# Six routing pieces instead of three, and the first picks woven with the second head's routing

## The chip, the cores and the metric

One Trainium2 core (of eight on the chip) runs the whole program in one launch. The time is that of the device in microseconds, the median of three runs: 1623.06 us (1621.56 to 1623.54). Everything is float32.

## The reference

A two-layer decoder trunk over 256 tokens of 1024 channels, batch 1. Each layer is a mixer with a residual and then a PEER retrieval with a residual; a last RMSNorm ends it.

- Layer 0's mixer: one input projection to 5120 columns, a gated MLP that mixes positions inside chunks of 128 and a retention of four heads with a state carried over the chunks, one output projection. Layer 1's mixer: latent attention of 8 heads with low-rank queries and keys.
- PEER, for each token: 8 retrieval heads. A query of 256 per head is split in two halves, each is scored against 128 keys, the 16 best of each side are taken, the 16 best of their 256 pairwise sums name 16 experts out of 128 x 128. The gates are the softmax of the 16 sums. Every expert is one row `u` and one row `v` of 1024 numbers:

```python
act = gelu(einsum('td,thkd->thk', xb, u_tab[eb]))
out = einsum('thk,thkd->td', gates * act, v_tab[eb])
```

So each token needs 128 rows of `u` and of `v`, 8 KB per expert, and those rows differ for every token.

## The kernel before

**Units and passes.** A unit u = 0 to 3 is a layer and a block of 128 tokens (layer 0 block 0, layer 0 block 1, layer 1 block 0, layer 1 block 1). Tokens lie on the 128 partitions. A unit has a mixer (`mixer0`, `mixer1`), a routing (`route`) and a pass over its 128 picks (8 heads x 16). A pick is one gather of `u` and `v` rows for all 128 tokens, 1 MB, issued by GpSimd (L455) into one of ten slots of `rows`. Two picks are a group, two groups a pair; a pass has 64 groups, 32 pairs.

**A group of picks** (`group_of_picks` on each engine): VectorE takes the dot product of each landed `u` with `h` (L1410); it adds the picks of the group before that are its own to `x` (`add_row`, L1391); ScalarE takes gelu of the two dots (L1028); VectorE multiplies with the gates (`pick_w`, L1421); ScalarE makes a diagonal matrix of the weight for each pick of TensorE's (L1035); TensorE multiplies it with the `v` row into PSUM (`moe`, L807). `te_picks_of(u, g)` says how many of the four picks of pair g are TensorE's; the rest are VectorE's. A slot is free for the gather ten picks later once its pick is multiplied or added, and GpSimd issues strictly in order.

**Weaving.** Each engine has its own written order. `interleave` runs all of unit 0's mixer and routing, then the four passes, and puts the mixer and routing of unit u + 1 (`stages_of`), and the rest of unit u's own routing (`rest_of`), as stages between the groups of pass u. A stage says `yield g`, its time in pairs; `Stages.run(g)` runs all with a time up to g. Before, stages were run only after every odd group. `ROUTE_AT` (18, 20) is the pair at which the next unit's routing begins.

**Steps of routing.** The heads are routed two at a time (unit 0: head 0, head 1, then pairs of heads), on VectorE, in three bursts, each its own stage: `best_of_sides` (16 best of each side, in two rounds of eight), `best_pairs` (16 best sums), `name_experts` (indices by one-hot products). ScalarE takes the exponential of the gates (`take_exp`), VectorE normalises them (`normalise_gates`). `EARLY_STEPS` says how many steps come in the pass before (for unit 0: before any picks), `step_at` when each begins. For unit 0, heads 0 and 1 are routed before the first group; head 0's first eight experts are named early, so that eight gathers can go. TensorE's queries of heads 2 to 7, their scores and the retention's states, and ScalarE's copies of them, also stand before the first group.

**Weights.** SyncE loads chunks of 1 MB (two per product of a projection) into a ring of five slots (three are used for unit 1), each when the product that used the slot is done (`wait_chunk_used`). The two last chunks of each layer stay for the next unit.

## Time and profile before

| | |
|---|---|
| median of three runs | 1623.06 us |
| the profiled execution | 1623.96 us, its span 1622.2 us |
| TensorE busy | 1306.2 us (81%) |
| VectorE busy | 1108.9 us (68%) |
| ScalarE busy | 373.7 us (23%) |
| GpSimd busy | 618.8 us (38%) |
| bytes through DMA | 654.40 MB, mean 403 GB/s |
| mean granted clock of TensorE | 0.918 of full speed |

A busy share is an average over the whole span. The rate of DMA is given for 40 slices of 40.6 us. In a line of the timeline, what stands in brackets is the idle time of the engine ahead of the instruction and what ended it. Pass u = 0 begins at about 148 us, the passes of u = 1, 2 and 3 at about 558, 927 and 1290.

### The profile page before, as it was taken

The page shows a single profiled execution, that of the slowest core. Times are in us where ns is not written, and L with a number is a line of the kernel's source. Part 1 is how long each engine was busy: PE and PEld are TensorE (multiplying, and loading weights), DVE is VectorE, ACT ScalarE, POOL GpSimd, SP SyncE. Part 2 cuts the span into 40 slices and gives each one's busy share as a digit, 9 for nine tenths or more (in the row PEclk, how much of TensorE's full clock was granted, in tenths as well). Part 3 has the DMA queues.
Part 4 walks back from the last instruction along what each step waited for, and adds up shares of the span by engine and source line. Part 5 has one row for each costly group of instructions (what it writes and reads, how often), then busy time and mean ns, then how long its engine had stood idle before and what let it go on. Part 6 is the DMA issues. An engine that isn't in the chain of part 4 may idle for free. (4 is left out here: it accounts for less than half of the span.)

```text
span 1622.2 us, 11637 instructions
## 1 busy us (share of the span) xinstructions
PE 1306.2 (81%) x3212; PEld 592.6 (37%) x3212; DVE 1108.9 (68%) x2635; ACT 373.7 (23%) x971; POOL 618.8 (38%) x528
## 2 busy tenths in 40 slices
PE   8998999577997687878798696889798776777766
PEld 3454344133443243433343242444344222222222
DVE  1116966795576786778648786778658786868665
ACT  0203231211222223132222222232222222122111
POOL 1002333334333444334333444335434445453551
PEclk9999999789997898999999898999999888898888
DMA  9967999999999999999999999999999999999995
GB/s 377 422 258 299 364 421 421 421 422 421 421 420 422 422 421 421 419 422 421 420 422 409 408 420 421 421 391 411 422 421 392 422 421 422 406 416 399 412 421 243
DMA packets 91600, 654.40 MB, mean 403 GB/s; under 512 B 10432, under 2 KB 10576, under 8 KB 13712
## 3 DMA queue, kind: packets, MB, share of 16 engines
q0 software_dynamic: 74400, 538.75, 80.5%
q1 hardware_dynamic: 17136, 114.92, 17.2%
q8 instruction: 25, 0.41, 0.1%
q14 instruction: 39, 0.32, 0.0%
HBM read 652.58 MB, written 1.05 MB: 403 GB/s over the span
## 5 line engine op out<-in xcount | busy, mean ns | idle before, releaser
L807 PE MATMUL moe<-rows,diag 128*128 128x512 f32 x1628 | 845.7, 673 | 279.1 <-ACT diag L1035 279.0
L455 POOL DMA_INDIRECT rows<-in_peer_uv,experts x512 | 611.9, 1195 | 961.8 <-PE moe L807 670.4
L1410 DVE CUSTOM_DVE_ANT_0 rows<-rows,h 128x1024 f32<-128x1024 f32 x512 | 620.7, 1225 | 316.5 <-DMA rows<-in_peer_uv,experts 314.4
L807 PEld LDWEIGHTS moe<-rows,diag 128*128 128x128 f32 x1628 | 336.4, 214 | 761.7 <-issue 375.4
L1028 ACT ACTIVATE gelus<-dots 128x2 f32<-128x2 f32 x256 | 52.1, 204 | 944.6 <-DVE dots L1410 944.4
L498 PE MATMUL ring<-w_ring,work 128*128 128x512 f32 x560 | 250.4, 598 | 10.3 <-DMA w_ring<-in_hy_w_in 3.8
L1035 ACT ACTIVATE diag<-ident,pick_w 128x128 f32<-128x128 f32 x407 | 146.9, 396 | 151.7 <-DVE pick_w L1421 148.0
L498 PEld LDWEIGHTS ring<-w_ring,work 128*128 128x128 f32 x560 | 105.0, 191 | 142.8 <-issue 125.3
L1391 DVE SCALAR_TENSOR_TENSOR x<-rows,pick_w,x 128x1024 f32<-128x1024 f32 x105 | 134.6, 1282 | 0.0
L498 PE MATMUL ring<-rows,work 128*128 128x512 f32 x192 | 86.4, 607 | 3.1 <-DMA rows<-in_hy_w_in 3.1
L1421 DVE TENSOR_TENSOR pick_w<-gelus,gates 128x2 f32<-128x2 f32 x256 | 40.9, 160 | 68.0 <-issue 49.3
L498 PEld LDWEIGHTS ring<-rows,work 128*128 128x128 f32 x192 | 36.9, 195 | 47.9 <-issue 46.7
L1410 DVE DVE_READ_ACCUMULATOR2_ANT dots<- 128x1 f32 x512 | 42.4, 83 | 0.0
L1028 ACT ACT_TABLE_LOAD x28 | 35.9, 1283 | 0.5
L819 ACT ACTIVATE work<-ring 128x512 f32<-128x512 f32 (+2 forms) x53 | 29.1, 578 | 14.6 <-PE ring L482 13.7
L819 ACT ACTIVATE qry<-ring 128x512 f32<-128x512 f32 (+1 forms) x34 | 19.1, 562 | 46.9 <-PE ring L729 25.2
L1345 DVE TENSOR_TENSOR route_work<-route_work,top_f 128x512 f32<-128x512 f32 (+2 forms) x36 | 22.8, 634 | 1.2
L1343 DVE TENSOR_TENSOR route_work<-side_f,iota 128x512 f32<-128x512 f32 (+2 forms) x36 | 22.8, 633 | 1.2
L1348 DVE TENSOR_REDUCE side_e<-route_work 128x32 f32<-128x512 f32 (+2 forms) x36 | 22.6, 627 | 1.2
L1095 DVE TENSOR_TENSOR x<-ring,x 128x512 f32<-128x512 f32 x8 | 5.3, 688 | 25.7 <-PE ring L498 25.6
L1010 ACT ACT_TABLE_LOAD x16 | 20.5, 1283 | 0.3
L1155 DVE TENSOR_TENSOR work<-ring,decay 128x512 f32<-128x512 f32 x2 | 1.4, 692 | 27.4 <-PE ring L538 27.4
(128 smaller groups left out, 653.1 us busy)
## 6 DMA issues: line engine op xcount, KB each, us to landing
w_ring<-in_hy_w_in SPq DMA_DIRECT2D x25, 1024.0 KB, 13.6
w_ring<-in_peer_w_q SPq DMA_DIRECT2D x22, 1024.0 KB, 9.6
rows<-in_hy_w_in SPq DMA_DIRECT2D x15, 1024.0 KB, 26.7
w_ring<-in_hy_w_out SPq DMA_DIRECT2D x11, 1024.0 KB, 14.3
rows<-in_peer_uv,experts POOLq DMA_INDIRECT x512, 17.5
w_ring<-in_mla_w_out SPq DMA_DIRECT2D x8, 1024.0 KB, 16.9
rows<-in_peer_w_q SPq DMA_DIRECT2D x6, 1024.0 KB, 5.3
w_ring<-in_mla_w_down SPq DMA_DIRECT2D x8, 704.0 KB, 12.9
```

The costliest lines, as they stand in the source:

```text
L455: pool.indirect_dma_start(rows[:, slot, :], None, a["peer_uv"], bass.IndirectOffsetOnAxis(experts[:, u % 2, p:p + 1], 0)).then_inc(rows_la ...
L498: mm = nc.tensor.matmul(bank, act[:, k % KD * P:(k % KD + 1) * P], w[:, k % 4, :], start=k == first, stop=k == last, skip_group_check=True)
L807: last = nc.tensor.matmul(moe[:, c * BANK:(c + 1) * BANK], diag[:, group % 2, k, :], rows[:, slot, D + c * BANK:D + (c + 1) * BANK], start ...
L819: nc.scalar.activation(dst, bank[0:parts, 0:width], func).then_inc(evac_of(u, name), 1)
L1028: nc.scalar.activation(gelus[:, group % 2, :], dots[:, group % 2, :], ACT.Gelu).then_inc(gelus_set, 1)
L1035: nc.scalar.mul(diag[:, group % 2, k, :], ident[:], pick_w[:, group % 2, k:k + 1]).then_inc(diag_set, 1)
L1343: step_done(nc.vector.tensor_tensor(hot, side_f[:, s, 0:np_].unsqueeze(2).broadcast_to([P, np_, TOPK]), iota[:].unsqueeze(1).broadcast_to( ...
L1345: step_done(nc.vector.tensor_tensor(hot_key.rearrange("p (m k) j -> p m k j", m=n), hot.rearrange("p (m k) j -> p m k j", m=n), keys[:, :, ...
L1348: step_done(nc.vector.tensor_reduce(side_e[:, s, 0:np_], hot_key, AX, ALU.add))
L1391: nc.vector.scalar_tensor_tensor(out=part, in0=rows[:, slot, D:2 * D], scalar=pick_w[:, group % 2, k:k + 1], in1=part, op0=ALU.mult, op1=A ...
L1410: last = nc.vector.tensor_tensor_reduce(out=rows[:, slot, 0:D], in0=rows[:, slot, 0:D], in1=h[:], scale=1.0, scalar=0.0, op0=ALU.mult, op1 ...
L1421: nc.vector.tensor_tensor(pick_w[:, group % 2, :], gelus[:, group % 2, :], gates[:, u % 2, g * GROUP:(g + 1) * GROUP], ALU.mult).then_inc( ...
```

## The change

1. A step is cut in six stages in place of three: `first_of_sides`, `rest_of_sides`, `first_of_pairs`, `rest_of_pairs`, `name_side` of side 0, `name_side` of side 1 with `name_experts`. The instructions of a step are the same and in the same order. `route_times` gives the six times and those of the exponential and of the normalising. Stages now run after every group, at (g - 1) / 2.
2. The times: an early step's pieces lie half a pair apart (3 pairs in all, as before). In unit 0, head 1 starts at -0.5 with a piece every quarter, step 2 at 2 with a piece every half pair, steps 3 and 4 at 7 and 13 with a piece a pair (before: 1, 7 and 12, a burst a pair). In the others, step 1 stays at 1 (half pairs), steps 2 and 3 begin at 6 and 13, a piece a pair (before 9 and 16, a burst a pair).
3. `EARLY_STEPS` of unit 0 is 1: only head 0 is routed before the first group. On TensorE and ScalarE the queries of heads 6 and 7, the scores of heads 4 to 7 and the states stand between the first groups: at -0.5 (ScalarE 0), 0.5 and 1.
4. `DELAY`: the mixer and routing of unit 1 run one pair later in pass 0.
5. `routes_at`, and by it TensorE's share of the picks, follows the new times: 86, 108, 108 picks in passes 0 to 2 as before, 111 in pass 3 where it was 105. In passes 1 and 2, pairs 7, 9, 11, 13, 15 and 17 have four, where 9, 10, 11 and 16, 17, 18 had.

```diff
@@ -48,7 +48,11 @@
 
 
 ROUTE_AT = (18, 20)
-EARLY_STEPS = (2, 1, 1, 1)
+EARLY_STEPS = (1, 1, 1, 1)
+
+LATE_TIMES = (((-0.5, 0.25), (2, 0.5), (7, 1), (13, 1)), ((1, 0.5), (6, 1), (13, 1)))
+
+DELAY = (1, 0, 0, 0)
 
 
 def steps_of(u):
@@ -71,19 +75,24 @@
     return u % BLOCKS
 
 
-def step_at(u, i):
+def route_times(u, i):
+
 
     early = EARLY_STEPS[u]
     if i < early:
-        return ROUTE_AT[layer_of(u)] + 5 + 3 * i
-    return (1, 7, 12)[i - early] if u == 0 else (1, 9, 16)[i - early]
+        at, gap = ROUTE_AT[layer_of(u)] + 5 + 3 * i, 0.5
+    else:
+        at, gap = LATE_TIMES[u > 0][i - early]
+    return [at + k * gap for k in range(6)] + [at + 3 * gap + 0.5, at + max(6 * gap, 3 * gap + 1)]
 
 
 def routes_at(u, g):
 
-    late = [step_at(u, i) for i in range(EARLY_STEPS[u], len(steps_of(u)))]
-    early = [step_at(u + 1, i) for i in range(EARLY_STEPS[u + 1])] if u + 1 < UNITS else []
-    return any(at <= g < at + 3 for at in late + early)
+    late = [route_times(u, i) for i in range(EARLY_STEPS[u], len(steps_of(u)))]
+    early = [route_times(u + 1, i) for i in range(EARLY_STEPS[u + 1])] if u + 1 < UNITS else []
+    early = [[t + DELAY[u] for t in times] for times in early]
+    spread = [int(t) == g for times in late + early for t in times[:6]]
+    return sum(spread) > 1 or any(spread) and (u == UNITS - 1 or g % 2 == 1)
 
 
 def te_picks_of(u, g):
@@ -148,9 +157,8 @@
             rest.run(-1)
         for g in range(GROUPS):
             group_of_picks(u, g)
-            if g % 2:
-                rest.run(g // 2)
-                after.run(g // 2)
+            rest.run((g - 1) / 2)
+            after.run((g - 1) / 2 - DELAY[u])
         rest.run(ALL)
         after.run(ALL)
 
@@ -701,7 +709,8 @@
                     wait_evac(pe, u, "oT0", "oT1")
                     project(u, f"out{i}", oT, KD)
 
-            def route(u):
+            def route(u, rest=False):
+
                 lay = layer_of(u)
                 at_group = ROUTE_AT[lay]
 
@@ -731,7 +740,7 @@
                                                 start=k == 0, stop=k == KD - 1, skip_group_check=True)
                     return last
 
-                if u == 0:
+                if u == 0 and not rest:
 
                     yield at_group
                     wait_evac(pe, u, "fT0")
@@ -754,9 +763,13 @@
                     queries(3)
                     scores(2)
                     query_transposes(3)
+                elif u == 0:
+                    yield -0.5
                     queries(4)
                     scores(3)
+                    yield 0.5
                     query_transposes(4)
+                    yield 1
                     scores(4)
 
                     for i in range(2):
@@ -810,7 +823,7 @@
                                                 skip_group_check=True)
                     last.then_inc(te_used, 1)
 
-            interleave(stages_of, lambda u: iter(()), group_of_picks)
+            interleave(stages_of, lambda u: route(u, True) if u == 0 else iter(()), group_of_picks)
 
         @block.scalar
         def _(act):
...
@@ -998,7 +1014,7 @@
                     yield at_group + 7
                     scores(3)
                     for i in range(EARLY_STEPS[u]):
-                        yield step_at(u, i) + 3
+                        yield route_times(u, i)[6]
                         take_exp(u, i)
 
             def take_exp(u, i):
@@ -1010,8 +1026,10 @@
                 nc.scalar.activation(part, part, ACT.Exp, scale=rs[:, u % 2, 1:2]).then_inc(exp_set, 1)
 
             def rest_of_route(u):
+                if u == 0:
+                    yield from route(u, True)
                 for i in range(EARLY_STEPS[u], len(steps_of(u))):
-                    yield step_at(u, i) + 3
+                    yield route_times(u, i)[6]
                     take_exp(u, i)
 
             def stages_of(u):
@@ -1250,11 +1268,6 @@
                     last = nc.vector.match_replace(rest[:, j, :], out_v[:, j, 0:8], values[:, j, :], LOWEST)
                 step_done(last)
 
-            def best16(values, rest, out_v, out_i):
-                best8(values, out_v, out_i, 0)
-                without_best8(values, rest, out_v)
-                step_done(best8(rest[:, 0:values.shape[1], :], out_v, out_i, 8))
-
             def route(u):
                 b, lay = block_of(u), layer_of(u)
                 if u == 0:
@@ -1262,9 +1275,17 @@
                     scale_blocks(u, "fT1", hT[:, 512:1024], G_FFN[0] + 4)
                     mean_squares([x[:, b, :]], junk0)
                     for i in range(EARLY_STEPS[u]):
-                        best_of_sides(u, i)
-                        best_pairs(u, i)
-                        name_experts(u, i, 8 if i == 0 else 0)
+                        first_of_sides(u, i)
+                        rest_of_sides(u, i)
+                        first_of_pairs(u, i)
+
+                        parts = ((0, TOPK // 2), (TOPK // 2, TOPK)) if i == 0 else ((0, TOPK),)
+                        for k0, k1 in parts:
+                            if k1 == TOPK:
+                                rest_of_pairs(u, i)
+                            for side in range(2):
+                                name_side(u, i, side, k0, k1)
+                            name_experts(u, i, k0, k1)
                         if i == 0:
                             take_ffn_rs(u)
                             take_h(u)
@@ -1277,75 +1298,97 @@
                     yield from route_steps(u, range(EARLY_STEPS[u]))
 
             def rest_of_route(u):
-                if u == 0:
-                    yield -1
-                    normalise_gates(u, 1)
                 yield from route_steps(u, range(EARLY_STEPS[u], len(steps_of(u))))
 
             def route_steps(u, which):
                 for i in which:
-                    yield step_at(u, i)
-                    best_of_sides(u, i)
-                    yield step_at(u, i) + 1
-                    best_pairs(u, i)
-                    yield step_at(u, i) + 2
+                    at = route_times(u, i)
+                    yield at[0]
+                    first_of_sides(u, i)
+                    yield at[1]
+                    rest_of_sides(u, i)
+                    yield at[2]
+                    first_of_pairs(u, i)
+                    yield at[3]
+                    rest_of_pairs(u, i)
+                    yield at[4]
+                    name_side(u, i, 0)
+                    yield at[5]
+                    name_side(u, i, 1)
                     name_experts(u, i)
-                    yield step_at(u, i) + 4
+                    yield at[7]
                     normalise_gates(u, i)
 
-            def best_of_sides(u, i):
+            def sides_of(u, i):
+                h0, h1 = steps_of(u)[i]
+                return (t.rearrange("p (j k) -> p j k", k=NKEYS)
+                        for t in (qry[:, h0 * 2 * P:h1 * 2 * P], sc_rest[:, 0:(h1 - h0) * 2 * P]))
+
+            def first_of_sides(u, i):
 
                 wait_evac(dve, u, f"sc{i}")
-                lay = layer_of(u)
+                sides, rest = sides_of(u, i)
+                best8(sides, top_v, top_i, 0)
+                without_best8(sides, rest, top_v)
+
+            def rest_of_sides(u, i):
+
+                _, rest = sides_of(u, i)
+                n = rest.shape[1]
+                step_done(best8(rest, top_v, top_i, 8))
+                step_done(nc.vector.tensor_copy(top_f[:, 0:n, :], top_i[:, 0:n, :]))
+
+            def pairs_of(u, i):
                 h0, h1 = steps_of(u)[i]
-                n = 2 * (h1 - h0)
-                sides = qry[:, h0 * 2 * P:h1 * 2 * P].rearrange("p (j k) -> p j k", k=NKEYS)
-                best16(sides, sc_rest.rearrange("p (j k) -> p j k", k=NKEYS), top_v, top_i)
-                step_done(nc.vector.tensor_copy(top_f[:, 0:n, :], top_i[:, 0:n, :]))
-
-            def best_pairs(u, i):
-
-                lay = layer_of(u)
+                n = h1 - h0
+                return (t.rearrange("p (m k) -> p m k", m=n) for t in (cand[:, 0:n * 256], qry[:, h0 * 2 * P:h1 * 2 * P]))
+
+            def first_of_pairs(u, i):
+
                 h0, h1 = steps_of(u)[i]
                 n = h1 - h0
                 pair = top_v[:, 0:2 * n, :].rearrange("p (m s) k -> p m s k", s=2)
-                pairs = cand[:, 0:n * 256].rearrange("p (m k) -> p m k", m=n)
+                pairs, rest = pairs_of(u, i)
                 step_done(nc.vector.tensor_tensor(pairs.rearrange("p m (i j) -> p m i j", i=TOPK),
                                                   pair[:, :, 0, :].unsqueeze(3).broadcast_to([P, n, TOPK, TOPK]),
                                                   pair[:, :, 1, :].unsqueeze(2).broadcast_to([P, n, TOPK, TOPK]), ALU.add))
-                cand_rest = qry[:, h0 * 2 * P:h1 * 2 * P].rearrange("p (m k) -> p m k", m=n)
-                if u == 0 and i == 0:
-
-                    step_done(best8(pairs, best_v, best_i, 0))
-                    without_best8(pairs, cand_rest, best_v)
-                    name_experts(u, i, 0, 8)
-                    step_done(best8(cand_rest, best_v, best_i, 8))
-                else:
-                    best16(pairs, cand_rest, best_v, best_i)
+                step_done(best8(pairs, best_v, best_i, 0))
+                without_best8(pairs, rest, best_v)
+
+            def rest_of_pairs(u, i):
+
+                h0, h1 = steps_of(u)[i]
+                n = h1 - h0
+                _, rest = pairs_of(u, i)
+                step_done(best8(rest, best_v, best_i, 8))
                 nc.vector.tensor_tensor(logits[:, h0:h1, :], best_v[:, 0:n, :], best_v[:, 0:n, 0:1].broadcast_to([P, n, TOPK]),
                                         ALU.subtract).then_inc(logits_set, 1)
 
-            def name_experts(u, i, k0=0, k1=TOPK):
-
-
-                lay = layer_of(u)
+            def name_side(u, i, s, k0=0, k1=TOPK):
+
                 h0, h1 = steps_of(u)[i]
                 n = h1 - h0
                 each = k1 - k0
                 np_ = n * each
-                flat = best_i[:, 0:n, k0:k1].rearrange("p m k -> p (m k)")
-                nc.vector.tensor_scalar(side_u[:, 0, 0:np_], flat, 4, None, ALU.logical_shift_right)
-                step_done(nc.vector.tensor_scalar(side_u[:, 1, 0:np_], flat, TOPK - 1, None, ALU.bitwise_and))
-                step_done(nc.vector.tensor_copy(side_f[:, :, 0:np_], side_u[:, :, 0:np_]))
+                if s == 0:
+                    flat = best_i[:, 0:n, k0:k1].rearrange("p m k -> p (m k)")
+                    nc.vector.tensor_scalar(side_u[:, 0, 0:np_], flat, 4, None, ALU.logical_shift_right)
+                    step_done(nc.vector.tensor_scalar(side_u[:, 1, 0:np_], flat, TOPK - 1, None, ALU.bitwise_and))
+                    step_done(nc.vector.tensor_copy(side_f[:, :, 0:np_], side_u[:, :, 0:np_]))
                 keys = top_f[:, 0:2 * n, :].rearrange("p (m s) k -> p m s k", s=2)
                 hot, hot_key = (t[:, 0:np_ * TOPK].rearrange("p (j k) -> p j k", k=TOPK) for t in (ones, found))
-                for s in range(2):
-                    step_done(nc.vector.tensor_tensor(hot, side_f[:, s, 0:np_].unsqueeze(2).broadcast_to([P, np_, TOPK]),
-                                                      iota[:].unsqueeze(1).broadcast_to([P, np_, TOPK]), ALU.is_equal))
-                    step_done(nc.vector.tensor_tensor(hot_key.rearrange("p (m k) j -> p m k j", m=n),
-                                                      hot.rearrange("p (m k) j -> p m k j", m=n),
-                                                      keys[:, :, s, :].unsqueeze(2).broadcast_to([P, n, each, TOPK]), ALU.mult))
-                    step_done(nc.vector.tensor_reduce(side_e[:, s, 0:np_], hot_key, AX, ALU.add))
+                step_done(nc.vector.tensor_tensor(hot, side_f[:, s, 0:np_].unsqueeze(2).broadcast_to([P, np_, TOPK]),
+                                                  iota[:].unsqueeze(1).broadcast_to([P, np_, TOPK]), ALU.is_equal))
+                step_done(nc.vector.tensor_tensor(hot_key.rearrange("p (m k) j -> p m k j", m=n),
+                                                  hot.rearrange("p (m k) j -> p m k j", m=n),
+                                                  keys[:, :, s, :].unsqueeze(2).broadcast_to([P, n, each, TOPK]), ALU.mult))
+                step_done(nc.vector.tensor_reduce(side_e[:, s, 0:np_], hot_key, AX, ALU.add))
+
+            def name_experts(u, i, k0=0, k1=TOPK):
+
+                lay = layer_of(u)
+                h0, h1 = steps_of(u)[i]
+                np_ = (h1 - h0) * (k1 - k0)
                 step_done(nc.vector.scalar_tensor_tensor(out=side_f[:, 0, 0:np_], in0=side_e[:, 0, 0:np_], scalar=float(NKEYS),
                                                          in1=side_e[:, 1, 0:np_], op0=ALU.mult, op1=ALU.add))
                 named = nc.vector.tensor_scalar(experts[:, u % 2, h0 * TOPK + k0:(h1 - 1) * TOPK + k1], side_f[:, 0, 0:np_],
```

## Rows read from the trace of the kernel before

**Rows 1.** The page, part 2: rate of DMA in 40 equal slices, and its bytes.

```profile
GB/s 377 422 258 299 364 421 421 421 422 421 421 420 422 422 421 421 419 422 421 420 422 409 408 420 421 421 391 411 422 421 392 422 421 422 406 416 399 412 421 243
DMA packets 91600, 654.40 MB, mean 403 GB/s; under 512 B 10432, under 2 KB 10576, under 8 KB 13712
```

**Rows 2.** Table of stretches; columns: stretch, busy us by engine, clock, DMA share, GB/s

```profile
80.00:110.00 30.00, 30.00 (x87) 14.95 (x86) 3.64 (x7) 1.90 (x4) 0.00 (x0) 1.00 0.54 208
...
126.00:150.00 24.00, 22.36 (x70) 11.17 (x70) 22.04 (x88) 7.19 (x13) 9.48 (x10) 1.00 0.67 269
150.00:180.00 30.00, 25.61 (x80) 13.25 (x79) 17.81 (x57) 12.31 (x27) 5.45 (x6) 0.94 0.79 305
180.00:230.00 50.00, 46.95 (x114) 20.25 (x113) 42.72 (x89) 13.69 (x28) 20.27 (x17) 1.00 1.01 423
...
1600.00:1622.00 22.00, 12.09 (x22) 4.58 (x20) 12.75 (x20) 3.59 (x9) 0.00 (x0) 0.81 0.23 96
```

**Rows 3.** The same table, five later stretches.

```profile
860.00:910.00 50.00, 36.91 (x95) 16.47 (x93) 42.38 (x117) 13.48 (x35) 20.60 (x19) 0.97 0.99 400
1070.00:1110.00 40.00, 35.18 (x120) 18.19 (x120) 29.26 (x56) 16.58 (x43) 19.00 (x14) 0.96 0.97 381
1220.00:1240.00 20.00, 20.00 (x66) 10.37 (x65) 17.50 (x64) 6.12 (x17) 8.70 (x8) 1.00 0.93 362
1400.00:1430.00 30.00, 24.06 (x50) 9.46 (x48) 25.80 (x60) 7.78 (x19) 15.39 (x14) 0.94 0.99 390
1470.00:1510.00 40.00, 30.42 (x60) 12.63 (x59) 33.20 (x75) 9.48 (x25) 18.19 (x16) 0.84 0.97 388
```

**Rows 4.** Instructions of VectorE in order of time: start us, length, engine, line, operation.

```profile
137.41 0.49 DVE L1242 MAX8 top_v<-qry 128x8 f32<-128x128 f32 x2
...
159.60 0.16 DVE L1421 TENSOR_TENSOR pick_w<-gelus,gates 128x2 f32<-128x2 f32 x1 [8.70 <-ACT gelus L1028]
```

**Rows 5.** The same for ScalarE, same stretch.

```profile
145.67 0.59 ACT L819 ACTIVATE work<-ring 128x512 f32<-128x512 f32 x1
...
158.06 1.28 ACT L1028 ACT_TABLE_LOAD   x1
```

**Rows 6.** The same for GpSimd's gathers.

```profile
163.39 1.11 POOL L455 DMA_INDIRECT rows<-in_peer_uv,experts  x1 [16.19 <-PE moe L807]
...
185.50 1.75 POOL L455 DMA_INDIRECT rows<-in_peer_uv,experts  x1 [3.91 <-DVE x L1391]
```

**Rows 7.** The same for TensorE.

```profile
145.43 7.03 PE L498 MATMUL ring<-w_ring,work 128*128 128x512 f32 x16
...
155.52 1.89 PE L766 MATMUL ring<-work 128*128 128x256 f32 x8
...
169.08 7.11 PE L498 MATMUL ring<-w_ring,work 128*128 128x512 f32 x16 [0.84 <-issue]
176.02 3.60 PE L807 MATMUL moe<-rows,diag 128*128 128x512 f32 x8
179.45 7.03 PE L498 MATMUL ring<-w_ring,work 128*128 128x512 f32 x16
```

**Rows 8.** VectorE in order of time, the pass u = 3, pairs 9 to 11.

```profile
1388.98 0.86 DVE L1242 MAX8 top_v<-qry 128x8 f32<-128x128 f32 x4
...
1394.41 1.22 DVE L1410 CUSTOM_DVE_ANT_0 rows<-rows,h 128x1024 f32<-128x1024 f32 x1
...
1399.98 0.68 DVE L1313 TENSOR_TENSOR route_work<-top_v 128x512 f32<-128x512 f32 x1
...
1410.57 0.17 DVE L1337 TENSOR_SCALAR side_u<-best_i 128x32 uint32<-128x32 uint32 x1
```

**Rows 9.** GpSimd's gathers by their line: time to landing.

```profile
DMA to landing us min/median/max: 5.6/17.5/33.4
```

**Rows 10.** TensorE in order of time, scores of the last mixer.

```profile
1066.44 0.59 PE L672 MATMUL ring<-work 128*128 128x256 f32 x2
...
1076.38 4.13 PE L807 MATMUL moe<-rows,diag 128*128 128x512 f32 x9
```

9 lines of the change are left out of this document (6 added, 3 removed).

## The prediction

> **What bounds the kernel now.** I read the page first, its traffic before its busy shares. 654.4 MB pass through the DMA engines, and in most slices at 419 to 422 GB/s [rows 1]. At 422 GB/s, the level of the full slices, the bytes alone take 654.4 / 0.422 = 1551 us of a span of 1622.2 us. No engine comes near that: TensorE has 1306 us of work, VectorE 1109. Every instruction of the change keeps the bytes as they are, so the change can only move the 71 us in which the engines of DMA were short of work. I call 422 GB/s less the rate of a stretch, over 422, times its length, the stretch's loss.
>
> Next, the table of stretches, to place the 71 us. 80 to 110 us loses 15.2 (weights wait for the first mixer's products), 126 to 150 loses 8.7 (nothing to gather until the first experts are named at 132), 150 to 180 loses (422-305)/422 x 30 = 8.3, and the end, 1600 to 1622, 17.0 [rows 2]; the first 40 us lose 4.3 (the first figure of the rate line of [rows 1]). Later, five short stretches: 860 to 910 loses 2.6, 1070 to 1110 3.9, 1220 to 1240 2.8, 1400 to 1430 2.3, 1470 to 1510 3.2, together 14.8 [rows 3]. Sum 68.3, so the list is nearly complete. The first mixer, the naming of the first eight experts and the tail are not touched. What the change can win or lose is 8.3 + 14.8 = 23.1 us, and whatever new losses it makes.
>
> **Part 1, the start.** Before: VectorE begins head 1 at 137.4 and ends the dots of group 0 at 159.60 - 8.70 = 150.9, but its pick_w comes only at 159.6, because it waits those 8.7 us for ScalarE's gelu [rows 4]. Less two dots of 1.2 and some 1.2 for two sets of gates, head 1 is 9.9 us. ScalarE was held by the copies of the last queries and states until 158.06, then loaded a table, 1.28 [rows 5]. GpSimd stood still for 16.19 us, from 147.2 to 163.4, with all ten slots taken [rows 6].
>
> After: group 0 stands ahead of head 1 and of the queries of heads 6 and 7. Step by step, by before's durations:
> - ScalarE is through with its copies for heads 4 and 5 at 145.67 + 0.59 = 146.3 [rows 5], table 1.3, gelu 0.2, VectorE's pick_w 148.0, diag and two TensorE picks at 1.8 us each (8 matmuls in 3.60 us, [rows 7]): 152. GpSimd's gather 10 goes at 150.4, 13 us sooner.
> - TensorE then does queries(4), 7.0, and scores(3), 1.0 [rows 7]: until 160. Group 1's one TensorE pick waits behind them, as does ScalarE in its copies, so group 2's gelu is at 160.7. Gathers 12, 13, 14 at 161.8, 163.1, 164.3.
> - Group 3: pick_w 167.7, TensorE pick until 170, then scores(4) and states 2.6 (the states alone 1.89, [rows 7]), transposes of the second mixer 1.0, and ScalarE its copies, the exponential of head 1 with a table (1.6), the mixer's scaling 2.2: until 177. The mixer's first product in4 (7.0, [rows 7]) needs that and ends at 183.4; group 4's picks stand behind it. Gathers 15, 16, 17 at 167.7, 170.2, 174.5, the eighteenth slot's successor at 185.3.
> - VectorE's head 1 now falls between its waits. These are in my schedule about 6 us (141.5 to 147.8), 1 (group 2) and 4.5 (group 4), in sum 11.5, against 8.7 before in the first alone. It is no gain and no large loss.
>
> DMA's side: 18 rows of 2.485 us (128 x 8 KB = 1.049 MB at 422 GB/s) are 44.7 us. The first go out at 133, the first weights at 183.4, so until 185.3 the loss is 7 (126 to 133) + 52.3 - 44.7 = 14.6. Before, it is 8.7 + 8.3 = 17.0 [rows 2]. Gain 2.4, which I round down to 2.3. The group later for the mixer is what keeps this small: before, SyncE was let go at 169.08 + 7.11 = 176.2 by in4 and at 186.5 by in5 [rows 7]; now it is 7 us later with the first and about 10 with the second. Bounds: if the copies and in4 overlap with the picks better than I queued them, 7 of the 8.3 go; if rows and weights run dry between 188 and 200, where VectorE (about 15 us for a pair of groups with routing and rotary), TensorE and DMA (9.94 for rows + 5 for a product's two weights) are level, it costs 3 more. I take +2.3 (from -3 to +7).
>
> **Part 2, thin pieces where pieces were thick (u = 3, steps 2 and 3; u = 1, 2 too).** A step of two heads costs three bursts of 5.0 to 5.4 us, one per pair of groups: in u = 3 the pair with a burst takes 1399.98 - 1388.98 = 11.0 and 1410.57 - 1399.98 = 10.6 us, of which 5.57 are the two groups [rows 8]. DMA brings four rows in 9.94. Three such pairs lose 2.6 us at least and their coarse releases more: 5.5 us in the two steps. After, the same 15.8 us lie in six pieces, one a pair: 5.57 + 2.65 = 8.2 < 9.94, VectorE always ahead. The additional TensorE picks of u = 3 (111 for 105, counted from the plan) are 6 x 1.8 = 11 us of an engine that then has four picks, 7.1 to 10, in 9.94: hidden; if the throttled clock pushed them over, it would cost 0.1 x 6. I take 5.2 of 5.5 (from 3 to 5.5). In u = 1, 2 the same steps lost nothing except in part 4.
>
> **Part 3, same density, finer (step 0 of u = 2 and 3, at 860 to 910 and 1220 to 1240).** Six pieces in three pairs: a pair is still 10.9 against 9.94, so 2.8 us of deficit build up, which is one row of ten. A landing takes 17.5 us in the median, 7 rows in flight [rows 9], so one row fewer need not show; the loss before comes from bursts that hold 2 or 3 more slots for 5 us. Of 5.4 us I take half, 2.7 (from 0 to 5.4). u = 1's step 0 and every step 1 lost nothing before and gain nothing.
>
> **Part 4, attention beside routing (1070 to 1110).** TensorE here does the moe picks up to 1066.4 and then scores of eight heads, 32 products of 0.6 to 0.7, without a break until 1076.4 [rows 10]; four rows of slots stay taken. That stays. Before it, a pair with 4 picks is now one with 3 (1.8 us less of TensorE) and 2.65 us of VectorE go; behind it, pieces at pairs 13, 14, 15 are new, beside ScalarE's exponentials of pair 13. I take +1 (from -2 to +3.9).
>
> **Other edits at nothing.** The order of head 0 is the same instructions in one line. Half steps need no instruction. The DELAY of u = 0 moves u = 1's early step to pair 24 to 26.5, its first rows are wanted at pair 29.5: hidden with 3 pairs to spare, and if not, one pair, 10 us. In the passes experts are named at pairs 3.5 (4.5 in u = 0), 11 (12) and 18, and asked for, ten slots ahead of their group, at 5.5, 13.5 and 21.5. Only head 1 has no spare: named after group 3 at 169.5, its first gather is let go at 170.2; each microsecond of delay there is one of the start.
>
> GpSimd's issue is 0.94 us and, beside a VectorE add, 1.75 [rows 6]. The Trainium skill, "SBUF — State Buffer", section "Who interferes with whom", says that VectorE's copies, casts and tensor_scalar in their 2-port mode, and its two-input instructions against GpSimd's reads, hold the shared port pair and that GpSimd is then fully blocked. By that rule pieces in every group meet more gathers than thick ones did; the wait is that of one instruction (0.2 to 0.7 us, [rows 8]), and the sum would be the same as long as rows are in flight, but up to 8 x 0.7 = 6 us worse in the start, where none is. The longer issues of the trace agree with the rule, and where gathers queue up behind others it did not show in the rate.
>
> **Sum.** 2.3 + 5.2 + 2.7 + 1 = 11.2. The profiled execution took 1623.96 (span 1622.2 and 1.76 around it): 1612.8. The median shown is 0.9 lower: **1612**.
>
> **Rivals.**
> - A: the smoothing at equal density gives nothing and the start neither (parts 1, 3, 4 at 0): only 5.2 remain, 1618. For it: the pair's work of 10.9 stays above 9.94 and the DMA engines were 99% busy there even at 400 GB/s [rows 3], so part of that loss may be slow packets rather than lack of work. Against: gaps of GpSimd of 6 to 7 us at every burst.
> - B: full recovery, parts at their upper ends: 7 + 5.5 + 5.4 + 2 = 20, 1603. For it: group 0 starts 11.6 us sooner. Against: in4 before group 4.
> - C, slower: the start starves. Group 1 waits behind queries(4), group 4 behind in4, group 5 and 6 behind in5, in6, each 7 us of TensorE, while no weights are on the way since the mixer is a pair later. If three of those holds empty the queue for 7 us each, the start loses 8.3 + 21 - 4 = 25, 17 more than before, and 9 of the others remain: 1632. It decides from 12 us of additional loss between 150 and 230. For it: rows 12 to 18 in my schedule are barely on time. Against: TensorE was in the same order before, with DMA full from 180 on at 423 GB/s [rows 2].
> - D: no change within 0.2%: the start loses about 8 more and the rest gains as forecast, or gates of spread steps come late. 1622.
>
> **Chances.** Forecast 0.50, A 0.22, B 0.12, C 0.07, D 0.09. 0.2% is 3.2 us, about what a measurement of this kernel tells from no change. A lies mostly beyond it: faster 0.82, same 0.11, slower 0.07. The range takes in the forecast's bounds, A and most of B: 1604 to 1620.
>
> **What would show it.** Right: group 0's pick_w near 148, gather 10 near 150, losses of under 1 us in u = 3 outside its tail, 150 to 190 at a loss of 6 to 9, the stretch of the scores in u = 2 still at 2 to 4. Wrong: DMA below 400 GB/s between 190 and 230, GpSimd waiting on "experts" after the start, or gaps in u = 1 and 2 near their attention that were not there.

## The result, and the profile after

The changed kernel takes 1624.39 us in the median (1621.62 to 1626.08), the kernel before, run beside it, 1622.40 (1620.70 to 1626.36), 22 runs each; the ratio is 1.0013, 95% interval 1.0007 to 1.0018. Forecast were 1612, between 1604 and 1620, and a gain of 0.7%. It is no change within 0.2%, on the slow side of it. The profiled execution took 1621.62 us (span 1619.5), the fastest of its 22, while the one shown of the kernel before took 1623.96; so below the traces say where time lies, and the medians what it costs.

The page of the kernel after, rate and bytes (compare [rows 1]), and its DMA queues:

```profile
GB/s 378 421 261 327 335 421 422 421 422 421 421 421 420 421 421 421 418 422 421 420 421 421 406 420 403 414 406 402 421 422 398 421 422 421 421 422 421 421 418 225
DMA packets 91602, 654.41 MB, mean 404 GB/s; under 512 B 10433, under 2 KB 10577, under 8 KB 13713
...
q8 instruction: 26, 0.43, 0.1%
q14 instruction: 40, 0.32, 0.0%
```

Slices 35 to 39, the thick pieces of pass 3, read 421, 422, 421, 421, 418 where they read 406, 416, 399, 412, 421. The last slice fell from 243 to 225, and slices 25 and 26 from 421 and 421 to 403 and 414.

The table of stretches, kernel after (columns as in [rows 2]):

```profile
126.00:150.00 24.00, 19.50 (x62) 9.59 (x61) 15.47 (x57) 9.17 (x16) 9.83 (x10) 1.00 0.69 279
150.00:180.00 30.00, 23.40 (x73) 12.25 (x72) 21.43 (x56) 10.79 (x26) 8.16 (x8) 0.90 1.00 407
180.00:190.00 10.00, 10.00 (x24) 4.46 (x23) 9.47 (x34) 3.70 (x7) 1.67 (x2) 0.95 0.34 110
190.00:230.00 40.00, 36.54 (x92) 16.18 (x91) 38.70 (x91) 9.83 (x23) 14.29 (x14) 1.00 1.01 423
860.00:910.00 50.00, 37.43 (x94) 16.16 (x92) 42.30 (x118) 13.55 (x36) 24.18 (x19) 0.97 1.01 413
990.00:1010.00 20.00, 15.62 (x30) 6.39 (x28) 15.97 (x50) 5.29 (x12) 8.75 (x8) 0.75 0.99 395
1010.00:1030.00 20.00, 19.76 (x80) 11.62 (x81) 16.30 (x46) 4.80 (x17) 8.41 (x9) 1.00 0.99 396
1070.00:1110.00 40.00, 34.92 (x115) 18.17 (x115) 32.53 (x90) 14.25 (x41) 15.28 (x13) 0.91 0.98 385
1220.00:1240.00 20.00, 20.00 (x66) 10.30 (x65) 17.47 (x62) 5.93 (x16) 8.34 (x8) 1.00 0.95 370
1400.00:1430.00 30.00, 19.68 (x44) 7.53 (x43) 21.46 (x47) 5.09 (x17) 14.09 (x12) 1.00 1.01 421
1470.00:1510.00 40.00, 28.93 (x57) 11.20 (x57) 28.14 (x54) 6.75 (x23) 18.87 (x16) 0.91 1.01 421
1600.00:1610.00 10.00, 7.01 (x15) 2.54 (x13) 6.57 (x12) 1.68 (x6) 0.00 (x0) 0.96 0.05 20
1610.00:1619.50 9.50, 1.98 (x4) 0.68 (x4) 4.94 (x6) 1.64 (x3) 0.00 (x0) 0.74 0.14 55
```

By the prediction's measure, (422 - rate)/422 times the length: the start (126 to 190) loses 8.1 + 1.1 + 7.4 = 16.6 against 17.0 before; 860 to 910 1.1 against 2.6; 1220 to 1240 2.5 against 2.8; 1070 to 1110 3.5 against 3.9; the two stretches of pass 3 0.1 and 0.1 against 2.3 and 3.2. New is a loss of 2.5 between 990 and 1030, where the kernel before had 422 GB/s:

```profile
990.00:1010.00 20.00, 15.09 (x31) 6.37 (x30) 14.33 (x32) 5.78 (x13) 9.25 (x8) 0.81 1.02 422
1010.00:1030.00 20.00, 18.89 (x80) 11.09 (x79) 14.59 (x28) 4.92 (x17) 10.23 (x9) 1.00 1.01 422
1600.00:1610.00 10.00, 7.21 (x14) 2.79 (x13) 6.46 (x12) 1.50 (x5) 0.00 (x0) 0.84 0.38 159
```

(kernel before, same view; the third row is for the end, below). VectorE has 50 + 46 instructions there in place of 32 + 28: step 2 now begins at pair 6, beside the mixer's stages. All in all some 5.4 us of the forecast 11.2 were won by that measure, and still the median is no lower.

Where they went shows at the end. VectorE of the kernel after, in order of time (start us, length, then in brackets the idle time ahead and what ended it):

```profile
1600.61 1.23 DVE L1453 CUSTOM_DVE_ANT_0 rows<-rows,h 128x1024 f32<-128x1024 f32 x1 [0.72 <-DMA rows<-in_peer_uv,experts]
...
1603.08 1.22 DVE L1453 CUSTOM_DVE_ANT_0 rows<-rows,h 128x1024 f32<-128x1024 f32 x1 [1.23 <-DMA rows<-in_peer_uv,experts]
...
1608.00 1.23 DVE L1453 CUSTOM_DVE_ANT_0 rows<-rows,h 128x1024 f32<-128x1024 f32 x1 [1.22 <-DMA rows<-in_peer_uv,experts]
```

The DMA engines are at 5% and 20 GB/s from 1600 to 1610 (above). A sixteenth of 422 GB/s is 26, so less than one engine at work makes that, and VectorE still waits for landings, one every 2.5 us. Nearly all the bytes were there sooner; the last part of each row was not.

**The 16 landings of a gather.** The trace has the time of each of the 16 increments by which a gather reports itself landed, one for each of the 16 DMA engines; the dot waits for the sixteenth. The 15th and 16th of rows 384 to 509 (pass 3), and how much more than 2.485 us a row they took in sum (worked out from the trace; lag is 16th less 15th, its mean):

```
kernel                        at the 15th  at the 16th   lag
before                           7.5          6.8        5.4
after                            1.7          6.0        6.2
e5, one burst a step            18.7         14.6        2.2
e6, eight slots                  7.6          7.5        0.5
e7, eight slots, thin pieces     2.3          5.4        1.6
```

The whole of part 2's gain is in the column of the 15th, 5.8 us. In that of the 16th, which everything waits for, 0.8 us are left. Fifteen engines are through with a row about 5 us, two rows, ahead of the last one. One engine alone is late: the 15th landing comes only 0.3 us behind the 14th in the mean of these rows. A burst of VectorE makes the fifteen idle, which is what the mean rate of 16 engines shows; the laggard hardly notices it.

Other traces say the same, so the trace of before was no odd one. With the old bursts in pass 3 and ten slots, e2, e9 and e12 (described below) lose 5.8 to 6.9 us at the 15th landing and 6.5 at the 16th; with thin pieces e1, e3, e4, e8, e10 and e11 lose 1.7 to 3.4 at the 15th and 5.9 to 6.0 at the 16th. In the kernel before, the bursts' rows (433 to 445 and 458 to 475) lose 6.0 us at the 15th landing and 2.6 at the 16th, of which 1.9 are two delays of another kind (e9 below).

### The profile page after: what moved, and what is told of

Same layout as the page of the kernel before. It is cut to its first block and busy times, and to the rows that moved or that the text cites. A ratio compares the mean times of both kernels' runs of the same rounds, so it can differ in the third digit from the quotient of the medians.

```text
span 1619.5 us, 11729 instructions
## 1 busy us (share of the span) xinstructions
PE 1305.3 (81%) x3236; PEld 591.7 (37%) x3236; DVE 1100.8 (68%) x2629; ACT 379.5 (23%) x980; POOL 619.2 (38%) x528
## 5 line engine op out<-in xcount | busy, mean ns | idle before, releaser
L463 POOL DMA_INDIRECT rows<-in_peer_uv,experts x512 | 612.4, 1196 | 959.8 <-PE moe L820 701.2
L506 PE MATMUL ring<-w_ring,work 128*128 128x512 f32 x560 | 254.0, 604 | 18.8 <-DMA w_ring<-in_hy_w_in 7.6
L1434 DVE SCALAR_TENSOR_TENSOR x<-rows,pick_w,x 128x1024 f32<-128x1024 f32 x99 | 126.8, 1281 | 0.0
L731 PEld LDWEIGHTS ring<-keysT,work 128*128 128x128 f32 x128 | 16.9, 193 | 9.0 <-issue 7.6
## 6 DMA issues: line engine op xcount, KB each, us to landing
rows<-in_peer_uv,experts POOLq DMA_INDIRECT x512, 17.5
```

The costliest lines, as they stand in the source:

```text
L463: pool.indirect_dma_start(rows[:, slot, :], None, a["peer_uv"], bass.IndirectOffsetOnAxis(experts[:, u % 2, p:p + 1], 0)).then_inc(rows_la ...
L506: mm = nc.tensor.matmul(bank, act[:, k % KD * P:(k % KD + 1) * P], w[:, k % 4, :], start=k == first, stop=k == last, skip_group_check=True)
L1434: nc.vector.scalar_tensor_tensor(out=part, in0=rows[:, slot, D:2 * D], scalar=pick_w[:, group % 2, k:k + 1], in1=part, op0=ALU.mult, op1=A ...
```

## The experiments

The ratio is to the kernel before, with its 95% interval. All kernels keep the bytes and the computation.

**e1, the kernel after again.**

> The changed kernel once more, unchanged, for a second profile. If its first profile is typical: loss of DMA (422 GB/s less the rate, over 422, times the length) in pass 3 outside the tail again under 1 us, at 180 to 190 us again about 7 us, at 1000 to 1020 again 2.6. If the first profile was a lucky one (1621.6 where the median is 1624.4), 2 to 4 us more of loss stand somewhere that it did not show.

1623.71 us beside 1622.75: 1.0005 [0.9996, 1.0014]; span 1621.6. Again there is no gain: it is within 0.2% of before, and whether it is slower at all lies inside the interval. Its rate loses in the same places, 0.3 us in the two stretches of pass 3, 7.4 from 180 to 190 and 2.5 from 990 to 1030. At its 16th landings pass 3 loses 5.9, as in the first trace.

**e2, the start alone; e3, the thin pieces alone; e4, pass 3 alone.** Each unit was given its own times, and a step with gap 0 its three old bursts:

```diff
-LATE_TIMES = (((-0.5, 0.25), (2, 0.5), (7, 1), (13, 1)), ((1, 0.5), (6, 1), (13, 1)))
+# e2: DELAY (1, 0, 0, 0), EARLY_STEPS[0] = 1, early steps in bursts
+LATE_TIMES = (((-0.5, 0.25), (2, 0.5), (7, 1), (13, 1)), ((1, 0), (9, 0), (16, 0)), ... x3)
+# e3: DELAY (0, 0, 0, 0), EARLY_STEPS[0] = 2, the order of the start as before
+LATE_TIMES = (((1, 0.5), (7, 1), (13, 1)), ((1, 0.5), (6, 1), (13, 1)), ... x3)
+# e4: the kernel before but for u = 3
+LATE_TIMES = (((1, 0), (7, 0), (12, 0)), ((1, 0), (9, 0), (16, 0)), ... x2, ((1, 0.5), (6, 1), (13, 1)))
```

> Only pass 0 as in the changed kernel (group 0 ahead of head 1, mixer of unit 1 a pair later, thin pieces in pass 0); the routing steps and TensorE's share in passes 1 to 3, and unit 1's early step, in the old three bursts. Theory 'parts add': the start is a tie in the profile (loss 126 to 230 of 16.5 for 17.0), so 0 to -1 against before, and passes 1 to 3 lose what they lost before. Rival 'the start costs': +2 to +4, and then the rest of the change is worth about 0.

> Start as before (heads 0 and 1 and all queries ahead of group 0, no delay), thin pieces at the new times and the new share of TensorE everywhere else. Theory 'parts add, passes 1 and 2 take back what pass 3 gives': -5.5 in pass 3, +2.6 around 1000 to 1020, small gains at 860 to 910: in sum -2 to -4. Rival 'the start costs': the whole 5 us, -4 to -6. Rival 'pass 3 was not typical': 0 to +2.

> The kernel before with only pass 3 changed: its steps 1 to 3 in thin pieces at the new times, and TensorE's 111 picks for 105. Theory 'thin pieces win where nothing else is woven in': -5 (from -4 to -6), losses at 1400 to 1430 and 1470 to 1510 gone. Rival 'the loss of before's profile was not typical of its runs': 0 to -2.

Measured beside 1622.75: e2 1623.17, 1.0002 [0.9993, 1.0011]; e3 1621.64, 0.9996 [0.9987, 1.0005]; e4 1621.65, 0.9990 [0.9981, 0.9999]. No part brings what it was given, and none costs much; e3 and e4 both miss their expected -2 to -4 and -5, and e4's number is that of its rival (a trace of before that was not typical), which the landings above rule out. e4 is the clearest: its stretches of pass 3 read

```profile
1400.00:1430.00 30.00, 20.48 (x41) 8.12 (x42) 21.62 (x44) 4.89 (x16) 12.38 (x11) 0.94 1.01 420
1470.00:1510.00 40.00, 26.02 (x51) 10.42 (x52) 27.54 (x57) 6.59 (x22) 18.86 (x15) 0.93 1.01 416
1600.00:1610.00 10.00, 5.82 (x12) 2.13 (x11) 6.32 (x11) 1.50 (x5) 0.00 (x0) 0.84 0.08 33
```

(table of stretches of e4): 4.8 of the 5.5 us are won in the rate, the tail is at 33 GB/s instead of 159, and the time is 1.6 us less by the ratio (0.2 to 3.1).

**e5, the opposite: one burst where there were three.** In pass 3, steps 2 and 3 each in one go of 15.8 us on the kernel before.

```diff
+    if gap == 0 and u == UNITS - 1 and i >= 2:
+        return [at] * 6 + [at + 1, at + 2]
```

> The kernel before, but steps 2 and 3 of pass 3 each as a single burst of 15.8 us of VectorE instead of three of 5.2. Theory 'one DMA engine lags, the other fifteen have slack' (in the first profiles the sixteenth of a gather's sixteen landings came 4 to 9 us after the fifteenth, and thin pieces won 5.5 us of mean rate but 0.8 us of the sixteenth): the mean rate loses 10 us or more in the two steps, the time only 2 to 6. Rival 'the mean rate is the bound': the time goes up with the mean rate's loss, 8 or more. Rival 'routing bursts never cost anything': 0.

1630.59 us (4 runs) beside 1622.37: 1.0047 [1.0032, 1.0063], +8.2 us; span 1629.9. Its rate in the two stretches of pass 3:

```profile
1400.00:1430.00 30.00, 22.42 (x46) 9.71 (x47) 23.55 (x47) 8.88 (x23) 13.12 (x11) 0.80 0.71 280
1470.00:1510.00 40.00, 26.91 (x56) 11.33 (x56) 31.42 (x71) 9.48 (x25) 17.22 (x14) 0.83 0.89 359
```

The rate loses 10.1 + 6.0 = 16.1 us, 10.6 more than before. The 15th landing loses 11.2 more, the 16th 7.8 more, and the time is 8.2 more (5.2 to 10.2 by the interval): it is the 16th that the time is nearer to. By its number the run missed the 2 to 6 us of the theory and fell to the rival (8 or more), so it is the landings that tell the two apart. At the first burst (rows 434 to 438) the 15th comes 10.8 us later and the 16th 5.6: 5 us are free, and the lag falls to 0.2 us. At the second (rows 462 and 463) the lag is only 1.2 us, and 4.1 of 4.8 us are paid. So what is longer than the lag is paid in full, and the lag is free only once until it has grown again.

**e6, eight slots in place of ten, and e7, e6 with e4's pass 3.**

```diff
-            return pick % ROWS
+            return pick % SLOTS        # SLOTS = 8; the same in wait_picks_done and rows_landed
```

> The kernel before with eight slots for gathered rows instead of ten. Theory of the lagging engine: two rows (5 us) less backlog for it, so the thick bursts reach it: +6 to +20 us in all, the lag of the sixteenth landing falls from 6 to about 2. Rival: the wait of the sixteenth is not backlog but a late last packet of every gather; then the lag stays at 5 to 8.

> As the kernel before with eight slots, but pass 3 with thin pieces. Theory of the lagging engine: with the backlog gone, thin pieces are now worth what they were forecast to be worth, 3 to 6 us against eight slots with thick bursts, where with ten slots they were worth about 1.6. Rival 'thin pieces win nothing anywhere': 0 to 1.6 against it.

e6 1628.95 beside 1622.37, 1.0039 [1.0023, 1.0054]; e7 1629.11, 1.0041 [1.0026, 1.0056]. The view of issues gives the median from a gather's issue to its landing in e6:

```profile
rows<-in_peer_uv,experts POOLq DMA_INDIRECT x512, 12.2
```

against 17.5 in [rows 9]. Two rows fewer in flight are 5.0 us fewer, and they come off the wait for the laggard alone: over rows 130 to 511 the lag falls from 6.0 to 0.9 us, and no rate is lost. All 7 us of e6 are lost before row 10 (176.2 against 169.1); passes 1 to 3 lose nothing more. The ninth and tenth slot are therefore held by the lag, and worth something at the start alone. So e6's time lies in its expected range for another reason than the one expected there: with no lag to hide them, the old bursts should have cost passes 1 to 3 more, and in pass 3 the 16th landing loses 7.5 us where it lost 6.8. e7 missed its expectation of 3 to 6 us: pass 3 is 2.1 better than e6's at the 16th landing, where ten slots gave 0.8, but the intervals are 2.5 us to either side, and the traces end 0.3 us apart. The direction agrees with the lag hiding the bursts; that it is all that hides them is not shown.

**e8, the kernel after without the delay.** `DELAY` is (0, 0, 0, 0), and scores(4) and the states stand with the transposes behind group 1.

> The changed kernel with the second mixer not a pair later: states and the last scores all after group 1, the mixer's first stage right behind them. Theory 'TensorE bounds the start': weights are let go some 8 us earlier (about 177 for 185.6), rows 12 to 17 correspondingly later, and the sum is a tie with the changed kernel, -1 to +2 us. Rival 'the later mixer is what costs': -2 to -4 against the changed kernel.

1621.45 beside 1622.37: 0.9995 [0.9986, 1.0004]. The delayed mixer is no gain; against the kernel after (1.0013 [1.0007, 1.0018]; e1 1.0005 [0.9996, 1.0014]) it looks like a loss of 2.9 or 1.6 us. The first is clear of the intervals and the second, of the same kernel, is not, so they do not settle it.

**e9, e12, e13: more instructions on one engine.** Instructions are themselves brought by DMA, in packets that the page counts under the queues named instruction (8 and 14). The 16th landing does not lose evenly. It comes every 2.48 or 2.49 us, and in pass 3 of the kernel before jumps by 0.86 to 0.98 us six times. Each jump stands 1 to 4 us behind an 8 KB packet of queue 14, instructions (read from the trace, us):

```
packet  1307.3  1310.8  1371.9  1425.2  1482.6  1558.0
jump    1308.5  1314.4  1374.9  1428.7  1484.3  1560.0
```

Other packets (1351.4, 1514.3) have none. So instructions were added that do nothing: waits on semaphores that long have their value, in passes 1 to 3 of the kernel before. Two such waits make one instruction.

```diff
+                for _ in range(6 if u else 0):            # e9: ScalarE, end of each group
+                    act.wait_ge(ident_landed, 16)
+                    for _ in range(6 if u else 0):        # e12: GpSimd, ahead of each gather
+                        pool.wait_ge(consts_landed, 16 * len(early))
+                for _ in range(12 if u else 0):           # e13: VectorE, end of each group
+                    dve.wait_ge(moe_added, u)
```

> The kernel before, with six more waits on ScalarE at the end of each group of passes 1 to 3, all on a semaphore that has long had its value (1152 instructions, nothing computed or waited for). In the traces so far the 16th landing of a gather loses about 0.96 us each time an 8 KB packet of instructions is fetched, and a packet holds about 128 instructions: 1152 more make 9 more packets. Theory (the one DMA engine that lands last and also fetches instructions sets the time): 9 x 0.96 = +8.6 us at the most, +5 to +9 us, and the trace has about 9 more of these packets. Rival (fetches cost only mean rate: 9 x 8 KB spread over 16 engines is below 0.2 us; the lag of the 16th landing has another cause): within 1 us of before.

1623.04 beside 1622.95: 1.0005 [0.9996, 1.0015]. The theory as written there fell: 576 instructions and 5 packets more, no time, and the packets that are new in it (712, 888, 1152, 1330 us among them) have no jump behind them. What was left was that the packets with a jump are another engine's.

> The kernel before, with six more waits ahead of each gather of passes 1 to 3 on GpSimd's queue, on a semaphore that has long had its value; e9 showed that two such waits make one instruction, so 1152 instructions and 9 more 8 KB packets. e9's five more packets of ScalarE cost nothing, and none of them stands beside a jump of the 16th landing, while those that recur every 57 us in pass 3 (1306, 1369, 1423, 1480, 1555) do, by 0.96 each. Theory: these recurring ones are GpSimd's or VectorE's, and only they go by the DMA engine that lands last; if they are GpSimd's, this kernel has 9 more jumps and is 5 to 9 us slower. If they are VectorE's: within 1 us of before. The rival, that the jumps only keep company with the packets: within 1 us here and in e13.

> The same on VectorE: twelve more waits at the end of each group of passes 1 to 3, 1152 instructions, 9 more 8 KB packets. If VectorE's packets are those with the jumps: 9 more jumps of 0.96 us and 5 to 9 us slower, and no change in e12. If they are GpSimd's: within 1 us of before, up to 2 us more for the time that the waits take on VectorE (six instructions in each group of 5 us, in which it is busy for about 70%).

e12 1621.36 beside 1622.93: 0.9990 [0.9981, 1.0000]. e13 1631.29 (4 runs): 1.0051 [1.0034, 1.0068], +8.4 us. Both have 1152 instructions more and 48 packets on queue 14, where before has 39. The page's queues of e12 and of e13 read the same:

```profile
q14 instruction: 48, 0.39, 0.1%
```

Counted from row 60 to row 510, landings late by 0.8 to 1.1 us: before 19, e9 19, e12 20, e13 27. Eight more for nine packets, and 8 x 0.95 = 7.6 us are all of the 7.4 us by which e13's span is longer (1629.6, 1622.2). In passes 1 to 3, 21 of e13's 25 such landings leave the 15th where it was (within 0.1 us), and 16 of 17 before: the packet holds up one engine, the one that lags. So VectorE's instructions hold up the landing that decides, and each 128 of them cost 0.93 us (8.4/9; 0.6 to 1.2 by the interval), 7.3 ns an instruction. That the lagging engine itself fetches them is the simplest reading; the trace does not say which engine served a packet. VectorE's own time is the rival: the trace has these waits 0.1 us apart, 0.6 us in a group. Against it stand the count of the landings, and that VectorE still waits 264 us for gathers (part 5 of the page of e13):

```profile
L1450 DVE CUSTOM_DVE_ANT_0 rows<-rows,h 128x1024 f32<-128x1024 f32 x512 | 618.2, 1224 | 289.0 <-DMA rows<-in_peer_uv,experts 264.2
```

Sized by the instruction, the packets agree: the Trainium skill, "Vector Engine (DVE) Microarchitecture Reference", section "1.2 Instruction fetch and dispatch (NX sequencer)", gives an instruction of VectorE 64 bytes, so 128 to a packet, and e12 and e13 show 1152/9 = 128.

**e10, e11: what is left of the parts.** e10 is e8's start with passes 1 and 2 in bursts and pass 3 thin; e11 is e4 again.

> The start of the kernel after with its one group of delay taken out again (as e8), passes 1 and 2 in the old bursts, pass 3 in thin pieces (as e4). If what e8 (0.9995) and e4 (0.9990) bring adds up, 0.998 to 0.9985, about -2.5 us. If pass 3 is the only part that pays, -1 to -2 us as e4. If both were chance, within 0.5 us of before.

> e4 once more: the kernel before with only pass 3 in thin pieces, to see whether its 0.9990 [0.9981, 0.9999] holds. The 16th landings of pass 3 gave 0.8 us back in the kernel after, so -1 us (0.9994), at the most -2 us; had the mean rate of all 16 engines been what counts, -5 us (0.997).

Beside 1622.95: e10 1621.61, 0.9993 [0.9984, 1.0002]; e11 1621.84, 0.9994 [0.9985, 1.0003]. With e4, pass 3's thin pieces bring about 1.3 us (0.9990 and 0.9994), near the 0.8 of the 16th landings and far from 5.2; e10's start adds nothing to it, so what e8 and e4 bring does not add up.

**e14, e15, e16: fewer instructions on VectorE.** Two waits are dropped that others imply.

```diff
                 dve.wait_ge(gelus_set, group + 1)
-                if group >= 2:
-                    dve.wait_ge(diag_set, TE_BEFORE[group - 1])
...
-                    if VE_BEFORE[group] + n:
+                    if n:
                         dve.wait_ge(ve_used, VE_BEFORE[group] + n)
```

> The kernel before without two waits of VectorE that others already imply: the one for ScalarE's diag in each group (254 instructions of their own, L1420) and the one for the last VectorE add of the group before (part of the 104 at L1390). Nothing that computes is changed, and the time of a dot or an add neither. Theory (each 128 instructions of VectorE cost the lagging DMA engine one packet, 0.93 us each in e13): about 340 fewer, 2 to 3 packets fewer, -1.9 to -2.8 us, 0.9983 to 0.9988. Rival (e13 was slower because its waits held up VectorE, in which case a few waits of 20 ns each are nothing in a kernel with 314 us of VectorE idle for gathers): within 0.5 us.

> e14's edit on e4's kernel (pass 3 alone in thin pieces). If the two add up: -1 and -2.3 make -3.3 us, 0.998. If thin pieces of pass 3 bring nothing beside fewer packets: -2.3 us as e14.

> e14's edit on e10's kernel (new start without the delay, pass 3 in thin pieces, passes 1 and 2 in bursts). -1.2 (e10) and -2.3 make -3.5 us, 0.9979; as e14 if the sum does not hold.

Beside 1622.64: e14 1619.95, **0.9986 [0.9977, 0.9994]**, -2.3 us; e15 1619.58, **0.9981 [0.9973, 0.9990]**, -3.1 us; e16 1620.77, 0.9990 [0.9981, 0.9998]. The trace of e14 has 205 instructions of VectorE fewer, not the 340 expected, and one packet fewer; by e13's 7.3 ns that is 1.5 us, inside the interval (1.0 to 3.7). The gain is measured and its size fits the price. That it comes by way of the landings is not shown: e14's trace has 19 late ones, as many as before. Pass 3's thin pieces add 0.8 to it (e15), within the noise; the new start takes 1.2 back (e16) from e14, a difference no larger than the interval. e14 and e15 are faster than both kernels; e15 is the fastest of all, 0.19% below the one before.

## Why the prediction was wrong

- **The measure, the first paragraph, is the step that failed.** It read the loss in the mean rate of 16 engines as time. The kernel waits for the last of the 16, and one engine is behind the other fifteen. Hold-ups of the fifteen that are shorter than their lead, 5.4 us in the mean of pass 3, cost little and bring little when they go: 5.8 us won at the 15th landing were 0.8 at the 16th.
- **Its signs were of the same kind.** All that the prediction named for being right came: group 0's pick_w at 147.26, gather 10 at 150.17, 0.2 us lost in the stretches of pass 3, 8.5 from 150 to 190, 3.5 at the scores. The time did not, as none of them looks at what is waited for last. Of the signs for being wrong, one came, the new gap at 990 to 1030.
- **Part 2** (+5.2) came true as written, to 0.1 us, in the rate: 2.3 + 3.2 went to 0.1 + 0.1. It was worth 0.8 us by the landings, 1.0 to 1.6 by the ratios of e4 and e11. This is the term mis-sized, by about 4 us.
- **Part 3** (+2.7): 1.8 in the rate (1.5 at 860, 0.3 at 1220). **Part 4** (+1): 0.4. Both by the same wrong measure: passes 1 and 2 together are 0.7 us shorter (rows 128 to 384 take 730.9 us after, 731.6 before), and e1 731.5.
- **Not in the sum:** step 2 of pass 2 beginning at pair 6 beside the mixer (990 to 1030, 2.5 us of rate). The prediction held that u = 1, 2 lost nothing outside part 4, and moved their steps without asking what they would meet. It also held that half steps need no instruction; the trace has 3127 of VectorE where the kernel before has 3092, by e13's price 0.3 us.
- **Part 1** (+2.3): the hand-made schedule held to within 0.7 us for three groups. Group 0's pick_w came at 147.26 (148.0), gather 10 at 150.17 (150.4), gathers 12 to 14 at 161.4, 162.6 and 163.9 (161.8 to 164.3), 15 to 17 at 167.0, 171.7 and 173.5 (167.7, 170.2, 174.5), gather 18 at 187.75 (185.3). TensorE, kernel after, in order of time:

```profile
147.92 3.70 PE L820 MATMUL moe<-rows,diag 128*128 128x512 f32 x8 [2.87 <-ACT diag L1053]
...
167.33 3.62 PE L820 MATMUL moe<-rows,diag 128*128 128x512 f32 x4 [4.08 <-ACT diag L1053]
...
176.96 8.80 PE L506 MATMUL ring<-w_ring,work 128*128 128x512 f32 x16 [2.51 <-issue]
185.60 4.88 PE L820 MATMUL moe<-rows,diag 128*128 128x512 f32 x11
```

  in4 took 8.80 us where [rows 7] has 7.03 and 7.11. Three waits stand ahead of it, 2.87, 4.08 and 2.51 us, where the kernel before has one of that size (2.83, ahead of group 0's picks). Behind the second and third the granted clock fell from 1.00 of full speed, the upper level of 2.4 GHz, to 0.73 and 0.75 in the mean, part of the time at the lower level of 1.2:

```profile
165.00:170.00 5.00, 2.67 (x3) 1.17 (x4) 4.83 (x12) 0.60 (x2) 1.18 (x2) 0.73 0.99 408
170.00:175.00 5.00, 4.45 (x26) 3.50 (x24) 3.27 (x5) 2.56 (x4) 2.07 (x2) 0.93 1.03 401
175.00:180.00 5.00, 3.04 (x5) 1.28 (x6) 0.49 (x4) 4.73 (x14) 0.00 (x0) 0.75 0.92 362
180.00:185.00 5.00, 5.00 (x12) 2.26 (x11) 4.61 (x20) 2.47 (x7) 0.00 (x0) 0.91 0.01 3
```

  (table of stretches, clock third from the end). From 180 to 185 DMA moves next to nothing: no weights ordered, no slot free. The kernel before has its hole from 160 to 165, also with a low clock:

```profile
160.00:165.00 5.00, 4.75 (x7) 2.03 (x8) 4.66 (x10) 1.09 (x4) 1.11 (x1) 0.66 0.03 13
```

  So the hole of the start has moved more than it has closed. Rows are landed 5.9 us sooner at row 10, 8.5 at row 30, 3.8 at row 60 and 0.3 at row 80: they had been put ahead of weights that have to come in the same pass all the same. The start is worth 0.2 us at row 128, and in e1 and e2 it is a loss of 0.4 and 2.1; single traces with the old start differ by 3 us there (554.0 in e11, 557.2 in e4), so these numbers say no more than that no gain is seen.
- **GpSimd beside VectorE:** of the twelve gathers after the tenth slot's, 150 to 194 us, most took 0.93 to 1.14 us, one 1.39 and one 1.66, and over the kernel a gather's issue has the same mean as before (1196 and 1195 ns). The prediction allowed up to 6 us of loss in the start for it. By the Trainium skill, "SBUF — State Buffer", section "Who interferes with whom", the engine that comes second to the shared ports is blocked for the whole instruction of the other; the two long issues, 0.45 and 0.72 us over 0.94, would agree with that, and no larger loss shows here.
- **Rivals.** D, no change, is what happened, but for a reason that it did not have: it asked for 8 us lost at the start. C's hold behind in4 was seen (180 to 185), once and not three times, with 7 us of rate and not 21. A's remark that the loss may be no lack of work was the right doubt, raised for part 3 and not for part 2, where it mattered.
- **Still open:** which of the 16 engines lags; why an 8 KB packet that takes 0.31 to 0.34 us holds the landing up by 0.96; and whether the delay of a pair costs its 2 us. A hint on that: the three traces with the delay (after, e1, e2) have 23 late landings, and those without it, with ten slots and no instructions added to VectorE, 18 to 21 (counted as under e13). How the lag builds up is seen in part: each late landing adds about 0.95 us to it (in e7's pass 3 it goes from 0.5 to 1.5, 2.4 and 3.5 us at rows 438, 459 and 494), and in pass 3 only a later 15th landing takes it down. What keeps it at 5 to 6 us with ten slots is not shown.

The waiting for the sixteenth is a rule too: the Trainium skill, "DMA: Bandwidth & Descriptors", section "Why a DMA increments its semaphore by 16 and not by 1", says that only the full 16 means that all data landed, and that the engines finish independently. The same page of the Trainium skill, section "Latency and other measured facts", calls two of the engines usually slower than the rest in traces. The 5.4 us between 15th and 16th landing agree with the first. With the second they agree in part, as here one engine is late and not two: the 15th landing is 0.3 us behind the 14th. The runs here show in addition that VectorE's instructions are part of the lag.

## What to carry to other kernels

Where a transfer is spread over all DMA engines and something waits for all of it, look at the last of its landings, not at the mean rate: a dip of the rate that is shorter than the last engine's lag costs little (0.8 of 5.8 us here), so closing it wins little. Before planning a gain from it, look whether the last stretch of the profile has consumers still waiting while the rate is near zero. In a kernel bound by DMA as this one is, an instruction of VectorE can have a price even where VectorE idles; try to merge or drop its waits.

## What the runs showed of the hardware that was not expected

- One landing of the 16 comes 6.0 us behind the other fifteen in the mean of rows 130 to 511 with ten slots (3.5 to 12.4), and 0.9 us with eight.
- 1152 more instructions of VectorE cost 8.4 us, 0.93 for 128, and made eight more of those landings late; ScalarE's and GpSimd's cost nothing that these runs can tell (1.0005 for 5 packets, 0.9990 for 9).
- In the new start, where TensorE waits 2.5 to 4.1 us three times, its clock was granted at 0.73 and 0.75 in two stretches of 5 us, and a product took 8.80 us in place of 7.03.
